# Pooling operands loaded and released at other places, and attention keys taken from the un-normalized operand

## The chip, the cores and the metric

The kernel runs as one program on the 8 cores of one Trainium2 chip, four cores to a die. The metric is the device time of one execution in microseconds (us), set by the slowest core. Times before: 1278.69 and 1300.85 us, median 1289.77 us.

## The reference, cut to what matters

Two blocks follow each other on x, 1024 tokens by 1024 features. The first block ends in

```
yB     = (multiscale_pool(uB, w_pool, pool_scale) * silu(zB)) @ w_branch_b
merged = sigmoid(gA) * yA + sigmoid(gB) * yB
x_new  = rmsnorm(x + gate_x * (merged @ w_out), final_norm_g)
```

`multiscale_pool` takes, in four groups of 256 channels, a windowed mean over 2, 4, 8 or 16 tokens less the token itself, multiplies it with a 256 by 256 matrix of the group and scales it. The second block begins with

```
h = rmsnorm(x_new, norm1_g) * (1 + scale) + shift      # the same with ctx
z = h @ w_in                                           # q, k, v and more
```

and runs a neighbourhood attention whose keys k and values v come from x_new and from 256 context tokens. For one token, h is a per-feature factor times a per-token factor (the two root-mean-squares) times the un-normalized x, plus a per-feature shift. So k can be had from h, or from the un-normalized x times the feature factor, multiplied by the token factor afterwards, plus (shift @ w_k).

## The kernel before, in words

All work is feature-major: 128 features on the partitions, tokens along the free axis. Each core owns 128 tokens and computes a window of 640 tokens (two halves of 320) and the 256 context tokens. Weights come as 101 tiles of 128 by 1024 (`wall`), two at a time in `w_raw`. For exact products each weight tile and operand is split in a high and a low float32r part (`w_hi`, `w_lo`, `xh`, `xl`), and a product is three matmuls (line 464). A unit is 24 matmuls of 320 tokens into one of two PSUM banks, `pb[0]` and `pb[1]`, used in turn; `bank_free` lets the next unit into a bank. SP issues the weight loads in a fixed order, POOL (in some stages ACT and DVE) splits each tile (lines 821 and 824). The order of every engine is written out by hand, each engine has its own block of code, and semaphores join them.

**Pooling stage.** After the last projection tile, a scan over five chunks (lines 2463 to 2492) builds the first block's attention output `oall`; its operands `f...` come on SP's queue (`f_load_*`), while POOL computes the averages (lines 866 to 889) that SP stores and reloads as `qd`. Then TensorE does 16 pooling units of two float32 matmuls (line 2516), weights straight from `w_raw`. For each unit DVE multiplies the bank with scale and silu(zB) into `yb` (line 1880), copies one element into `tick` to free the bank (line 1884), ACT makes the high part `bh` (line 1240) and DVE the low part `bl` (line 1870). `zb`, the gate operand, has room for two of its eight tiles; the next is loaded on ACT's queue when one is used up (line 1232), and ACT takes its silu (line 1219) between the groups. `yb` lies where `orstd` lies, so the root of the attention output (line 1263) waits for the last low part. Behind it stands branch B: tiles of two units (`pe_tile`), the bank of which DVE empties into `mix` (`unit_of_b`, line 1907) after ACT's sigmoid of the gate loaded by `o_load_gb` (line 1255), and the means `o_means` (line 2499).

**Key stage.** The eight `T_OUT` tiles (line 2534) give x_new in `mix`: DVE adds each unit (line 1987), ACT squares it (1340), DVE sums the squares over tiles (1996). DVE also sums and scales the context (2014, 2018, 2022), ACT and POOL split it (1363, 903). After the last tile the mean of the squares (2540) gives the token factor `z_root`; only then DVE scales the window (2004), ACT adds the shift and takes the high part (1347, 1349) and POOL the low part (910). The four key tiles (line 2544) run context, half 0, half 1; tile 0 waits for each feature tile of `xh` and `xl`. ACT evicts the banks (1375). Meanwhile DVE takes the core's own tokens from the window by flags: six steps from `mix` into `x2`, and twelve from `xh` and `xl` into `own` (`taken`, 2042). Four value tiles (line 2580) follow, then `own` is used (2596).

Of the kernel before, what the change touches and what calls it, by code (L numbers as in the profile page):

```python
# [9 lines left out]
ALU = mybir.AluOpType  # L10

P = 128
# [81 lines left out]
def build(nc, modt, modw, cond, crow, cols, mats, tabs, hmask, inv, omask, sgb, sgn, xT, ctxT, ctx2T, wall, ring,  # L94
# [3 lines left out]
    with ctx:  # L98
# [205 lines left out]
        zb, _ = at("zb", [P, 2, W], osq_at)  # L304
        osq, a = at("osq", [P, 2, W], osq_at)
        yb, _ = at("yb", [P, 2, HW], a)
        orstd, _ = at("orstd", [P, W], a)
# [8 lines left out]
        q_y = sem("q_y")  # L316
# [28 lines left out]
        scaled, _ = at("scaled", [P, 3, W], b)  # L345
# [51 lines left out]
        z_used = sem("z_used")  # L397
        dve_own = sem("dve_own")
# [35 lines left out]
        RECIPROCAL = in_turn(4, "context", "window", "window's second half")  # L434
        SQUARED = {"window": 1, "own": KT + 1, "conv": KT + 2, "residual": KT + 3, "last": 2 * KT + 3}
# [72 lines left out]
        def unit_width(t0):  # L508

            return (H, TA) if t0 < T_Q else (HW, W)  # L510

# [129 lines left out]
        def _(sp):  # L641
# [132 lines left out]
            for s in range(10):  # L774
                if T_S + 3 + s <= T_POOL:
                    weight(T_S + 3 + s)
# [7 lines left out]
            sp.wait_ge(unit_done, UNIT[T_POOL])  # L784
            for c in range(6):
# [9 lines left out]
            for t in range(T_POOL + 1, T_RING):  # L795
                weight(t)


            sp.wait_ge(own_made, 1)
# [18 lines left out]
        def _(pool):  # L818
# [74 lines left out]
            pool.wait_ge(w_split, T_POOL)  # L893
            for t in range(2):
                pool.sem_inc(w_high, 1)
                pool.sem_inc(w_split, 1)
            for t in range(T_POOL + 2, T_SV):
                split_next(t)
                if t == T_K2:

                    for k in range(KT):
                        pool.wait_ge(xh_ready, 3 * KT + k + 1)
                        nc.gpsimd.tensor_tensor(xl[:, k, T:TA], ctx_raw[:, k, :], xh[:, k, T:TA],
                                                ALU.subtract).then_inc(xl_ready, 1)
                if t == T_K2 + 1:

                    for n in range(2):
                        for k in range(KT):
                            pool.wait_ge(xh_ready, (4 + n) * KT + k + 1)
                            nc.gpsimd.tensor_tensor(xl[:, k, window_half(n)], scaled[:, k % 3, window_half(n)],  # L910
                                                    xh[:, k, window_half(n)], ALU.subtract).then_inc(xl_ready, 1)
# [16 lines left out]
        def _(act):  # L928
# [283 lines left out]
            for grp in range(2):  # L1212
                act.dma_start(zb[:, grp, :], proj_d[T_ZB + grp][:, 0:W]).then_inc(q_z[grp], 16)

            def q_silu(grp):

                for n in (2 * grp, 2 * grp + 1):
                    act.wait_ge(q_z[n % 2], 16 * (n // 2 + 1))
                    act.activation(zb[:, n % 2, :], zb[:, n % 2, :], ACT.Silu).then_inc(q_sil, 1)
# [9 lines left out]
            q_silu(0)  # L1229

            def z_load(n):
                act.dma_start(zb[:, n % 2, :], proj_d[T_ZB + n][:, 0:W]).then_inc(q_z[n % 2], 16)

            def q_gate(grp):

                for n in (2 * grp, 2 * grp + 1):
                    for half in range(2):
                        u = 2 * n + half
                        act.wait_ge(q_y, u + 1)
                        act.activation(bh[:, n, window_half(half)], yb[:, u % 2, :], ACT.Copy)\  # L1240
                           .then_inc(q_yh, 1)
                    if n + 2 < 8:
                        z_load(n + 2)
# [1687 lines left out]
```

## Time and profile before

| | |
|---|---|
| runs | 1278.69, 1300.85 us |
| profiled execution | 1300.77 us, its slowest core 7 has a span of 1299.0 us, 1.8 us lie around it |
| spans of the cores in it | 1249.5 to 1299.0 us |
| granted TensorE clock in it | 0.908 to 0.973 of full |
| busy on core 7 | TensorE 94%, VectorE (DVE) 58%, ScalarE (ACT) 34%, GpSimd (POOL) 29% |
| DMA | 230.75 MB, mean 178 GB/s |

All stretches below are microseconds from the start of core 7's span. A matmul group counts as busy from its first issue to its modelled end, so a busy TensorE may still run at a lowered clock; the granted clock stands beside it. A float32 matmul leaves two records, a float32r matmul one. Some matmul records are missing from the trace.

### The profile page before, as it was taken

How to read it: one execution, taken by the hardware profiler on the slowest of the kernel's cores; microseconds unless marked ns; L12 is line 12 of the kernel's file. 1: busy time of each engine (PE TensorE's matmuls, PEld its weight loads, DVE VectorE, ACT ScalarE, POOL GpSimd, SP SyncE). 2: the span in 40 equal slices, each digit the busy share in tenths (PEclk: the TensorE clock that was granted, in tenths of full speed). 3: DMA queues.
4: the chain of work that ended last, by engine and by line, in shares of the span. 5: the costliest groups of instructions: out<-in, count | busy, mean ns of one | idle time of the engine just before them, and what ended most of it. 6: DMA issues, size and time to landing. Idle time of an engine off the chain costs nothing.

```text
span 1299.0 us, 19097 instructions; the slowest of 8 cores (1249.5 to 1299.0 us)
## 1 busy us (share of the span) xinstructions
PE 1223.2 (94%) x7708; PEld 1125.9 (87%) x7708; DVE 755.5 (58%) x1203; ACT 440.2 (34%) x703; POOL 376.0 (29%) x221
## 2 busy tenths in 40 slices
PE   5899999999999999999999799999889998889997
PEld 1578888889999999999998589999869786789997
DVE  2675996626989777772112576662679818443311
ACT  2454211155455556532213563112261035310000
POOL 1233221134440000004652255554686711000000
PEclk9888888999999999999999888887969998888887
DMA  9962979864454666447857542333201294077760
GB/s 277 328 201 89 315 245 320 267 191 141 132 160 151 198 195 202 139 148 221 294 191 256 162 155 85 120 133 118 65 17 49 67 318 164 20 241 246 249 220 17
DMA packets 98807, 230.75 MB, mean 178 GB/s; under 512 B 8480, under 2 KB 48224, under 8 KB 93472
## 3 DMA queue, kind: packets, MB, share of 16 engines
q1 hardware_dynamic: 70640, 172.49, 43.1%
q10 hardware_dynamic: 28080, 57.04, 12.1%
q8 instruction: 61, 1.00, 0.3%
q14 instruction: 26, 0.21, 0.1%
HBM read 191.62 MB, written 37.88 MB: 177 GB/s over the span
## 4 chain that ended last, share of the span: by engine, by line
PE 79%; DVE 7%; DMA 7%; POOL 3%; ACT 2%; issue 2%; SPq 0%; ACTq 0%; DVEq 0%; POOLq 0%
PE pb L464 48%; PE g L2610 9%; PE pb L2768 4%; DMA w_raw<-in_wall 3%; PE g L2381 2%; PE g L2404 2%; DMA mod_raw<-in_modt 2%; PE g L2285 1%; PE g L2580 1%; PE g L2342 1%; POOL w_lo L824 1%; DVE x L2054 1%; DVE cv_sum L2089 1%; DMA zb<-proj_d 1%; POOL w_hi L821 1%
## 5 line engine op out<-in xcount | busy, mean ns | idle before, releaser
L464 PE MATMUL pb<-xh,w_hi 128*128 128x320 f32 (+2 forms) x1112 | 378.1, 340 | 11.8 <-POOL xl L910 4.5
L464 PE MATMUL pb<-xh,w_lo 128*128 128x320 f32 (+2 forms) x1112 | 369.5, 332 | 0.0
L464 PE MATMUL pb<-xl,w_hi 128*128 128x320 f32 (+2 forms) x1112 | 369.2, 332 | 0.0
L464 PEld LDWEIGHTS pb<-xh,w_hi 128*128 128x128 f32 x1112 | 219.7, 198 | 27.8 <-issue 7.6
L464 PEld LDWEIGHTS pb<-xh,w_lo 128*128 128x128 f32 x1112 | 220.2, 198 | 9.8 <-issue 0.5
L464 PEld LDWEIGHTS pb<-xl,w_hi 128*128 128x128 f32 x1112 | 219.9, 198 | 9.2
L821 POOL TENSOR_TENSOR w_hi<-w_raw,one 128x1024 fp32r<-128x1024 f32 x43 | 93.1, 2165 | 212.7 <-PE pb L464 145.2
L824 POOL TENSOR_TENSOR w_lo<-w_raw,w_hi 128x1024 fp32r<-128x1024 f32 x43 | 126.0, 2930 | 3.4
L1492 DVE CUSTOM_DVE_ANT_0 prod<-mod_later,crow_sb 128x1024 f32<-128x1024 f32 x56 | 83.0, 1482 | 27.2 <-DMA mod_later<-in_modw 15.0
L2610 PE MATMUL g<-f_x,r_raw 128*128 128x130 f32 (+1 forms) x704 | 94.9, 308 | 3.9 <-DVE f_x L2232 3.8
L2610 PEld LDWEIGHTS g<-f_x,r_raw 128*128 128x128 f32 x704 | 94.4, 223 | 4.4 <-DVE f_x L2232 4.4
L464 PE MATMUL pb<-bh,w_hi 128*128 128x320 f32 x256 | 85.6, 334 | 7.4 <-DVE mix L1907 4.8
L1700 DVE TENSOR_TENSOR w_lo<-w_raw,w_hi 128x1024 fp32r<-128x1024 f32 x30 | 37.9, 1263 | 89.8 <-ACT w_hi L984 89.6
L1063 ACT ACTIVATE stage<-pb 128x320 f32<-128x320 f32 x86 | 37.1, 432 | 147.9 <-PE pb L464 147.9
L464 PE MATMUL pb<-bh,w_lo 128*128 128x320 f32 x256 | 84.2, 329 | 0.0
L464 PE MATMUL pb<-bl,w_hi 128*128 128x320 f32 x256 | 84.1, 329 | 0.0
L984 ACT ACTIVATE w_hi<-w_raw 128x1024 fp32r<-128x1024 f32 x54 | 57.1, 1057 | 43.1 <-DMA w_raw<-in_wall 20.6
L836 POOL TENSOR_TENSOR w_lo<-w_raw,w_hi 128x1024 fp32r<-128x1024 f32 x14 | 35.1, 2507 | 93.8 <-ACT w_hi L984 93.8
L464 PEld LDWEIGHTS pb<-bh,w_hi 128*128 128x128 f32 x256 | 53.9, 210 | 9.0 <-issue 3.2
L861 POOL MEMSET up<- 128x8 f32 x4 | 0.2, 104 | 199.8 <-DMA pt_d<-pt 199.8
L464 PEld LDWEIGHTS pb<-bh,w_lo 128*128 128x128 f32 x256 | 53.9, 211 | 0.3
L464 PEld LDWEIGHTS pb<-bl,w_hi 128*128 128x128 f32 x256 | 53.9, 211 | 0.0
(360 smaller groups left out, 2145.7 us busy)
## 6 DMA issues: line engine op xcount, KB each, us to landing
w_raw<-in_wall SPq DMA_DIRECT2D x87, 512.0 KB, 3.9
r_raw<-in_ring SPq DMA_DIRECT2D x84, 512.0 KB, 4.9
mod_later<-in_modw SPq DMA_DIRECT2D x28, 1024.0 KB, 11.1
proj_d<-stage ACTq DMA_DIRECT2D x44, 320.0 KB, 3.2
mod_raw<-in_modt SPq DMA_DIRECT2D x8, 1024.0 KB, 15.0
w_raw<-in_wall ACTq DMA_DIRECT2D x14, 512.0 KB, 8.3
vc<-proj_d SPq DMA_DIRECT2D x9, 512.0 KB, 5.8
xin<-in_xT SPq DMA_DIRECT2D x2, 2048.0 KB, 19.9
```

What stands on the lines that cost most here:

```text
L464: mm = pe.matmul(pb[bank][:, 0:n], w[:, b, wc:wc + P], x[:, k, tokens], start=(count == 0), stop=(count == total - 1))
L821: nc.gpsimd.tensor_tensor(w_hi[:, b, :], w_raw[:, b, :], one[:, 0:1].to_broadcast([P, 1024]), ALU.mult).then_inc(w_high, 1)
L824: nc.gpsimd.tensor_tensor(w_lo[:, b, :], w_raw[:, b, :], w_hi[:, b, :], ALU.subtract).then_inc(w_split, 1)
L836: nc.gpsimd.tensor_tensor(w_lo[:, b, :], w_raw[:, b, :], w_hi[:, b, :], ALU.subtract).then_inc(w_split, 1)
L984: act.activation(w_hi[:, t % 2, :], w_raw[:, t % 2, :], ACT.Copy).then_inc(w_high, 1)
L1063: act.activation(stage[:, b, window_half(n)], pb[u % 2][:, 0:HW], ACT.Copy, scale=scale_of(t)) .then_inc(bank_free[u % 2], 1)
L1492: nc.vector.tensor_tensor_reduce(out=prod[:, :], in0=raw, in1=crow_sb[:, row, :], scale=1.0, scalar=0.0, op0=ALU.mult, op1=ALU.add, accum_ ...
L1700: nc.vector.tensor_tensor(w_lo[:, t % 2, :], w_raw[:, t % 2, :], w_hi[:, t % 2, :], ALU.subtract).then_inc(w_split, 1)
L2381: mm = pe.matmul(g[:, 2 + m % 4, CH * h:CH * h + CH], keys[:, h, :], queries[:, h, :], start=True, stop=True)
L2404: mm = pe.matmul(g[:, first, DV * (h % 2):DV * (h % 2) + DV], kt_at(p % 2)[:, 2 * d + h // 2, DK * (h % 2):DK * (h % 2) + DK], vt_at(p % 2 ...
L2610: mm = pe.matmul(bank[:, 0:n], r_raw[:, r % R_RAW, P * k:P * k + P], operand[:, k, tokens], start=begun and k == kts[0], stop=ended and k ...
L2768: mm = pe.matmul(pb[m % 2][:, 0:OWN], r_raw[:, r % R_RAW, P * (n % KT):P * (n % KT) + P], hid[:, f, :], start=(f == 0), stop=(f == FT - 1))
```

## The change

Pooling: `zb` gets room for all eight tiles (`zb_early`, `zb_late`), loaded by two transfers on ACT's queue before the scan, and ACT takes two silus behind each of the first four chunks of the scan. The two pooling weight tiles get a buffer of their own, `pool_w`, and are loaded on ACT's queue; so the first two tiles of branch B go into `w_raw` at the scan's start, and the counters of `w_raw` are stepped by DVE and by the scan's matmuls. The multiply itself frees the bank (no `tick`). `orstd` no longer shares its place with `yb`; the gate loads, the root and the squares move to earlier places in ACT's order.

Keys: ACT and DVE make high and low parts of `mix` times the feature factor tile by tile inside `T_OUT` (`raw_high`, `raw_low`), and two extra columns with the shift. DVE takes over the context's low part, and its scaling moves to tiles 4 to 6. Three key tiles run on that raw operand; DVE multiplies each bank with the token factor (`keys_scaled`), ACT scales by 0.125 and adds the shift's product (`window_keys`). The fourth key tile goes feature by feature through both halves, so that the normalized operand, which the values need, can overwrite the raw one behind it (`window_high`, `window_low`, both now 640 wide; POOL has no part of it). `own` is taken from `mix` in six steps, `x2` copied from it, and `own` normalized by itself. The values begin with the context blocks.

```diff
-        zb, _ = at("zb", [P, 2, W], osq_at)
+        zb_early, _ = at("zb_early", [P, 5, W], arena + 20 * KB)
+        zb_late, _ = at("zb_late", [P, 3, W], arena + 53 * KB)
...
+        pool_w = [at("pool_w0", [P, 1024], arena + 61 * KB)[0], at("pool_w1", [P, 1024], a)[0]]
...
-                if t in (T_POOL + 2, T_POOL + 3):
-                    sp.wait_ge(unit_done, UNIT[t - 1])
                 sp.dma_start(w_raw[:, t % 2, :], wall[t]).then_inc(w_in[t % 2], 16)
...
+            for t in range(2):
+                weight(T_POOL + 2 + t)
...
-                if t == T_K2:
-                    for k in range(KT):
-                        pool.wait_ge(xh_ready, 3 * KT + k + 1)
-                        nc.gpsimd.tensor_tensor(xl[:, k, T:TA], ctx_raw[:, k, :], xh[:, k, T:TA],
-                                                ALU.subtract).then_inc(xl_ready, 1)
...
-            for grp in range(2):
-                act.dma_start(zb[:, grp, :], proj_d[T_ZB + grp][:, 0:W]).then_inc(q_z[grp], 16)
+            zb_d = proj_d[T_ZB:T_ZB + 8, :, 0:W].rearrange("t p n -> p t n")
+            act.dma_start(zb_early[:, :, :], zb_d[:, 0:5]).then_inc(q_z[0], 16)
+            act.dma_start(zb_late[:, :, :], zb_d[:, 5:8]).then_inc(q_z[1], 16)
+            for t in range(2):
+                act.dma_start(pool_w[t][:, :], wall[T_POOL + t]).then_inc(q_w, 16)
...
-            q_silu(0)
...
+                if c < 4:
+                    q_silu(c)
...
-            for grp in range(3):
-                q_gate(grp)
-                q_silu(grp + 1)
+            o_load_gb(0)
+            q_gate(0)
             act.wait_ge(unit_done, UNIT[T_POOL] + 4)
             o_load_za(0)
+            q_gate(1)
+            o_root(0)
+            q_gate(2)
+            o_squares(1)
             q_gate(3)
-            act.wait_ge(unit_done, UNIT[T_B])
-            o_load_gb(0)
-            act.wait_ge(q_yl, 16)
-            o_root(0)
-            o_squares(1)
             for h in range(0, HEADS - 2):
...
+            def raw_high(k):
+                act.activation(xh[:, k, 0:W], mix[:, k, :], ACT.Copy, scale=both_gain[:, k:k + 1])\
+                   .then_inc(xh_ready, 1)
...
+            def window_high(k):
+                act.wait_ge(t_ready, 4 * KT + k + 1)
+                if k < KT - 1:
+                    act.wait_ge(x_used, k + 1)
+                else:
+                    act.wait_ge(unit_done, UNIT[T_K2 + 3] + 2)
+                act.activation(xh[:, k, 0:W], scaled[:, k % 3, :], ACT.Identity,
+                               bias=modx[:, 24 + k:25 + k]).then_inc(xh_ready, 1)
...
+            def window_keys(t):
+                for n in (1, 0):
+                    u = window_unit(t, n)
+                    act.wait_ge(bank_free[u % 2], u // 2 + 2)
+                act.activation(keys[:, t, 0:W], keys[:, t, 0:W], ACT.Identity, scale=0.125,
+                               bias=key_shift[:, t:t + 1])
...
+            dve.wait_ge(w_split, T_POOL)
+            for t in range(T_POOL, T_B):
+                dve.sem_inc(w_in[t % 2], 16)
+                dve.sem_inc(w_high, 1)
+                dve.sem_inc(w_split, 1)
...
-                        zb[:, n % 2, half], ALU.mult, ALU.mult).then_inc(q_y, 1)
-                    dve.wait_ge(q_y, u + 1)
-                    nc.vector.tensor_copy(tick[:, :], yb[:, u % 2, 0:1]).then_inc(bank_free[unit % 2], 1)
+                        zb_tile(n)[:, half], ALU.mult, ALU.mult).then_inc(bank_free[unit % 2], 1)
...
+            def raw_low(k):
+                    xl[:, k, 0:W], mix[:, k, :], both_gain[:, k:k + 1], xh[:, k, 0:W],
+                    ALU.mult, ALU.subtract).then_inc(xl_ready, 1)
...
+            def context_low(k):
+                dve.wait_ge(xh_ready, HIGH["context", k])
+                nc.vector.scalar_tensor_tensor(
+                    xl[:, k, T:TA], ctx_raw[:, k, :], modc[:, 24 + k:25 + k], xh[:, k, T:TA],
+                    ALU.add, ALU.subtract).then_inc(xl_ready, 1)
...
+                raw_low(t)
+                if t == 0:
+                    dve.wait_ge(xh_ready, HIGH["shift"])
+                    nc.vector.tensor_tensor(
+                        xl[:, :, W:W + 2], modx[:, 24:32].unsqueeze(2).to_broadcast([P, KT, 2]),
+                        xh[:, :, W:W + 2], ALU.subtract).then_inc(xl_ready, 1)
+                if t == 2:
                     dve.wait_ge(sq_ready, SQ1 + 1)
                     nc.vector.tensor_reduce(ctx_sum[:, :], ctx_sq[:, :, :].rearrange("p k n -> p n k"),
                                             mybir.AxisListType.X, ALU.add).then_inc(side_dve, 1)
-                if t == 5:
+                if t == 3:
                     dve.wait_ge(std_ready, ROOT["context"])
                     nc.vector.reciprocal(ctx_root[:, :], ctx_root[:, :]).then_inc(rstd_ready, 1)
-                if t == 6:
+                if t in (4, 5):
                     dve.wait_ge(rstd_ready, RECIPROCAL["context"])
-                    for k in range(KT):
-                        nc.vector.scalar_tensor_tensor(
-                            ctx_raw[:, k, :], ctx_raw[:, k, :], gain[:, 1, k:k + 1], ctx_root[:, :],
-                            ALU.mult, ALU.mult).then_inc(t_ready, 1)
+                    for k in range(KT)[rows_half(t - 4)]:
+                        context_scaled(k)
+                if t in (5, 6):
+                    for k in range(KT)[rows_half(t - 5)]:
+                        context_low(k)
...
+            def keys_scaled(t, n):
+                u = window_unit(t, n)
+                dve.wait_ge(unit_done, u + 1)
+                if n:
+                    nc.vector.tensor_scalar(key_shift[:, t:t + 1], pb[u % 2][:, HW:HW + 1], 0.125, None, ALU.mult)
+                nc.vector.tensor_tensor(keys[:, t, window_half(n)], pb[u % 2][:, 0:HW], z_root[:, window_half(n)],
+                                        ALU.mult).then_inc(bank_free[u % 2], 1)
...
+            def window_scaled(k):
+                if k >= 3:
+                    dve.wait_ge(xl_ready, NORMED + k - 3)
+                nc.vector.scalar_tensor_tensor(
+                    scaled[:, k % 3, :], mix[:, k, :], both_gain[:, k:k + 1], z_root[:, :],
+                    ALU.mult, ALU.mult).then_inc(t_ready, 1)
...
+            window_reciprocal(1, "window")
+            keys_scaled(0, 1)
+            window_reciprocal(0, "window's second half")
+            keys_scaled(0, 0)
+            taken(own, mix, range(0, 2))
+            keys_scaled(1, 1)
+            keys_scaled(1, 0)
+            taken(own, mix, range(2, 4))
+            keys_scaled(2, 1)
+            keys_scaled(2, 0)
+            for k in range(3):
+                window_scaled(k)
+            for k in range(2):
+                window_low(k)
+                window_scaled(k + 3)
+            keys_scaled(3, 1)
+            keys_scaled(3, 0)
+            for k in range(2, KT):
+                window_low(k)
+                if k + 3 < KT:
+                    window_scaled(k + 3)
+            taken(own, mix, range(4, len(PLACES)))
+            nc.vector.tensor_copy(x2[:, :, :], own[:, :, EDGE:EDGE + E]).then_inc(own_made, 1)
+            dve.wait_ge(own_made, 1)
+            taken(own_root, z_root[:, :].unsqueeze(1), range(len(PLACES)))
+            for k in range(KT):
+                v = nc.vector.scalar_tensor_tensor(own[:, k, :], own[:, k, :], both_gain[:, k:k + 1],
+                                                   own_root[:, 0, :], ALU.mult, ALU.mult)
+            chain(v)
+            chain(nc.vector.tensor_tensor(own[:, :, :], own[:, :, :],
+                                          modx[:, 24:32].unsqueeze(2).to_broadcast([P, KT, REGION]), ALU.add))
+            for m, block_of in ((0, slice(0, CH)), (1, slice(2 * CH, REGION))):
+                flag = COL["flags"] + len(PLACES) + m
+                v = nc.vector.tensor_scalar(own[:, :, block_of], own[:, :, block_of], col[:, flag:flag + 1],
+                                            None, ALU.mult)
+            v.then_inc(own_made, 1)
...
+            pe.wait_ge(w_split, T_K2 + 4)
+            for n in (1, 0):
+                u = window_unit(3, n)
+                pe.wait_ge(bank_free[u % 2], u // 2 + 1)
+            for k in range(KT):
+                for n in (1, 0):
+                    u, b = window_unit(3, n), (T_K2 + 3) % 2
+                    for i, (w, x) in enumerate(((w_hi, xh), (w_lo, xh), (w_hi, xl))):
+                        tokens = window_part[n]
+                        mm = pe.matmul(pb[u % 2][:, 0:tokens.stop - tokens.start], w[:, b, P * k:P * k + P],
+                                       x[:, k, tokens], start=(k == 0 and i == 0), stop=(k == KT - 1 and i == 2))
+                        if k == 0 and n == 1 and i == 0:
+                            mm.then_inc(w_begun, 1)
+                    if k == KT - 1:
+                        mm.then_inc(unit_done, 1)
+                if k < KT - 1:
+                    mm.then_inc(x_used, 1)
+            keys_unit(3, UNIT[T_K2 + 3] + 2, slice(T, TA))
...
+                for c in (5, 6, 0, 1, 2, 3, 4):
+                    if t == 0 and c == 6:
+                        for u in (UNIT[T_V2] - 2, UNIT[T_V2] - 1):
+                            pe.wait_ge(bank_free[u % 2], u // 2 + 2)
+                    if c == 0:
+                        pe.wait_ge(xl_ready, NORMED + 2 * t + 1)
```

## Rows read from the trace of the kernel before

**Rows 1.** Span and granted clock of the slowest core.
```profile
core 7: 1299.0 us, clock 0.909
```

**Rows 2.** Stretches: length, busy PE, PEld, DVE, ACT, POOL (records), clock, DMA share, GB/s.
```profile
705.20:752.10 46.90, 36.94 (x152) 26.72 (x152) 28.31 (x55) 23.75 (x34) 13.40 (x6) 0.93 0.57 183
760.00:910.00 150.00, 147.34 (x872) 144.93 (x871) 84.05 (x87) 42.39 (x46) 81.41 (x37) 0.81 0.36 114
883.30:937.10 53.80, 53.80 (x338) 53.47 (x338) 24.46 (x26) 9.63 (x14) 33.46 (x15) 0.87 0.26 82
937.10:970.00 32.90, 22.61 (x77) 17.98 (x77) 24.01 (x26) 22.59 (x50) 25.63 (x26) 0.64 0.08 27
970.00:1044.80 74.80, 70.94 (x402) 62.79 (x400) 65.13 (x27) 5.44 (x12) 48.82 (x12) 1.00 0.23 74
```

**Rows 3.** TensorE's waits: line, releaser, us in total, times, longest.
```profile
PE g L2540 <- DVE z_sum L1996: 5.7, 1, 5.7
PE pb L2516 <- DVE tick L1884: 5.2, 5, 1.9
PE pb L464 <- DVE mix L1907: 4.8, 2, 2.6
PE pb L464 <- POOL xl L910: 4.5, 5, 2.9
```

**Rows 4.** Chain in order of time: start, us, what.
```profile
296.42 3.52 PE pb L464 x24
...
708.62 5.51 DMA zb<-proj_d
...
735.02 6.54 DMA mix<-proj_d
```

**Rows 5.** Timeline of TensorE at the pooling stage's start: start, us, instructions.
```profile
705.23 2.42 PE L2516 MATMUL pb<-qd,w_raw 128*128 128x320 f32 x8 [1.18 <-ACT oall L1224]
```

**Rows 6.** Instructions by line, 705 to 752: busy us, mean ns, idle before.
```profile
L1870 DVE TENSOR_TENSOR bl<-yb,bh 128x320 fp32r<-128x320 f32 x16 | 8.9, 566 | 3.3 <-ACT bh L1240 3.3
L1880 DVE SCALAR_TENSOR_TENSOR yb<-pb,col,zb 128x320 f32<-128x320 f32 x16 | 8.8, 550 | 12.5 <-ACT zb L1219 9.8 <-PE pb L2516 2.1
...
L1219 ACT ACTIVATE zb<-zb 128x640 f32<-128x640 f32 x8 | 5.8, 735 | 6.2 <-DMA zb<-proj_d 6.1
...
L2499 PE MATMUL g<-osq_first,mat 128*128 128x320 f32 x8 | 2.3, 432 | 0.0
...
L1263 ACT ACT_TABLE_LOAD x1 | 1.3, 1283 | 0.0
```

**Rows 7.** Stretches of the scan, columns as in rows 2.
```profile
668.50:680.00 11.50, 11.50 (x90) 11.08 (x90) 3.31 (x8) 1.52 (x3) 4.68 (x6) 1.00 0.44 134
680.00:700.00 20.00, 20.00 (x160) 19.38 (x159) 4.57 (x12) 3.26 (x6) 6.82 (x10) 1.00 0.94 315
```

**Rows 8.** Instructions by line, 883 to 1045, columns as in rows 6.
```profile
L2054 DVE SCALAR_TENSOR_TENSOR own<-xl,col,own 128x3072 f32<-128x3072 f32 x4 | 18.7, 4683 | 0.1
...
L1996 DVE TENSOR_TENSOR z_sum<-z_sum,z_sq 128x640 f32<-128x640 f32 x7 | 9.0, 1285 | 6.7 <-ACT z_sq L1340 6.7
...
L1987 DVE SCALAR_TENSOR_TENSOR mix<-pb,modx,mix 128x320 f32<-128x320 f32 x16 | 8.5, 541 | 28.5 <-PE pb L464 23.6 <-DMA mix<-in_xT 4.8
...
L2022 DVE SCALAR_TENSOR_TENSOR ctx_raw<-ctx_raw,gain,ctx_root 128x256 f32<-128x256 f32 x8 | 7.3, 978 | 0.0
...
L2014 DVE TENSOR_REDUCE ctx_sum<-ctx_sq 128x256 f32<-128x2048 f32 x1 | 3.9, 3850 | 0.0
...
L2018 DVE RECIPROCAL ctx_root<-ctx_root 128x256 f32<-128x256 f32 x1 | 1.7, 1741 | 0.0
```

**Rows 9.** Timeline of DVE: two-input 128x640 operations beside POOL's splits and alone.
```profile
799.65 0.89 DVE L1916 SCALAR_TENSOR_TENSOR oall<-oall,col,zal 128x640 f32<-128x640 f32 x1
...
803.00 2.89 DVE L1916 SCALAR_TENSOR_TENSOR oall<-oall,col,zal 128x640 f32<-128x640 f32 x1
...
843.31 2.05 DVE L1955 TENSOR_TENSOR bl<-mix,bh 128x640 fp32r<-128x640 f32 x1 [0.88 <-ACT bh L1309]
```

More of the change, by code:

```diff
@@ L794, in _ @@
             q_load(3)
-            for t in range(T_POOL + 1, T_RING):
+            for t in range(T_B + 2, T_RING):
                 weight(t)
+            sp.wait_ge(t_ready, 5 * KT)
             sp.wait_ge(own_made, 1)
@@ L2042, in taken @@
-            def taken(dst, src, width, before, then=None):
-                whole = [n for n, p in enumerate(PLACES) if p >= before and p - before + width <= W]
+                dve.wait_ge(rstd_ready, RECIPROCAL[half])
+            def keys_scaled(t, n):
[5 more added lines that the diff above has]
+                                        ALU.mult).then_inc(bank_free[u % 2], 1)
@@ L2045, in taken @@
+            def taken(dst, src, steps):
+                whole = [n for n, p in enumerate(PLACES) if p >= CH and p - CH + REGION <= W]
                 order = whole[:1] + [n for n in range(len(PLACES)) if n != whole[0]]
-                steps = [(n, x) for n in order for x in ((src,) if then is None else (src, then))]
-                for i, (n, x) in enumerate(steps):
-                    first = PLACES[n] - before
-                    lo, hi = max(first, 0), min(first + width, W)
+                for i in steps:
+                    n = order[i]
+                    first = PLACES[n] - CH
+                    lo, hi = max(first, 0), min(first + REGION, W)
@@ L2060, in _ @@
-            dve.wait_ge(xl_ready, 6 * KT)
-            taken(x2, mix, E, 1)
-            taken(own, xh, REGION, CH, then=xl)
+                        chain(nc.vector.scalar_tensor_tensor(to, src[:, :, lo:hi], flag, to, ALU.mult, ALU.add))
+            window_reciprocal(1, "window")
[5 more added lines that the diff above has]
+            keys_scaled(1, 0)
@@ new lines, in _ @@
+            window_part = (slice(0, HW), slice(HW, W + 2))
+            for t in range(3):
+                u = UNIT[T_K2 + t]
+                pe.wait_ge(w_split, T_K2 + t + 1)
+                if t == 0:
+                    pe.wait_ge(xl_ready, LOW["context", KT - 1])
+                keys_unit(t, u, slice(T, TA)).then_inc(w_begun, 1)
+                if t == 0:
+                    pe.wait_ge(z_used, KT - 1)
+                    for n in (1, 0):
+                        mm = pe.matmul(g[:, n, 0:HW], mean_d, z_sum[:, window_half(n)], start=True, stop=True)
+                    mm.then_inc(o_st, 1)
+                    pe.wait_ge(xl_ready, LOW["raw", KT - 1])
+                for n in (1, 0):
+                    keys_unit(t, window_unit(t, n), window_part[n])
@@ L2566, in parts @@
                 return ((wh, oh), (wl, oh), (wh, ol))
-            pe.wait_ge(std_ready, ROOT["own"])
-            for u in (UNIT[T_V2] - 2, UNIT[T_V2] - 1):
-                pe.wait_ge(bank_free[u % 2], u // 2 + 2)
+            pe.wait_ge(std_ready, ROOT["window's second half"])
             for t in range(4):
```

188 lines of the change are left out of this document (84 added, 104 removed).

## The prediction, made before the run

> **What bounds the kernel now.** I read the spans first [rows 1]: core 7 ends last, and the page gives its TensorE 94% busy, so time can only come from the few places where TensorE waits, or from its clock. The table of stretches finds two such places [rows 2]. In the pooling stage, 705.2 to 752.1, TensorE is busy 36.9 of 46.9 us, and much of that is modelled busy time of matmuls held at a full bank. From the last `T_OUT` tile's end to the last value, 937.1 to 1044.8, that is 32.9 + 74.8 = 107.7 us; in its first part the granted clock is 0.64, in the second 1.00. The list of TensorE's waits names four causes [rows 3]: the sum of squares (one wait of 5.7), `tick` (5.2), the branch's `mix` (4.8) and the window's low part from POOL (4.5). The chain shows what lies behind the pooling waits [rows 4]: a `zb` load of 5.51 us and a gate load of 6.54 us, both on the path. The line view agrees: ACT's silu idles 6.1 us for `zb`, and DVE's gate multiply 9.8 us for the silu [rows 6].
>
> I work on core 7 of the profiled execution: 1300.77 us, 1299.0 of span and 1.8 around it. That is 11 us above the median of 1289.77 and level with the slower run. A saving found here I take off the median.
>
> **Pooling, ideal.** One unit is two of the eight records of 2.42 us [rows 5], four records to a unit, so 1.21 us with its bank free. Sixteen take 19.4. Two sets of means are 2.3 each [rows 6]; the branch's tile 0 is two units of 3.52 [rows 4] and one unit of tile 1 follows before the point where the stretch ends. From 705.2: 19.4 + 2.3 + 7.0 + 2.3 + 3.5 = 34.5, against 46.9: **12.3 us to gain**. DVE's work per unit falls to 0.55 + 0.57 [rows 6], 17.9 in all, under TensorE's 19.4; that hides it, and without this cover it would cost up to 1.1 a unit. `tick` goes at no further gain, being within that count.
>
> Taken off: the root's table load (1.28) and the root itself (an estimate: as long as the silu of the same 640 columns, 0.74) now stand between ACT's high parts [rows 6]. DVE waits for those and TensorE behind it; with two banks ahead, some 1.2 of the 2.0 is hidden, leaving 0.8 (bounds 0 and 2.0). The gate load now starts before group 0, more than its 6.54 us [rows 4] before the sigmoid wants it: nothing, or 4.8 [rows 3] if it came late.
>
> **Loads moved into the scan.** Six more `zb` tiles (1.97 MB), two pooling tiles and the first two tiles of branch B (1.05 MB each pair) now queue at the scan's start on ACT's queue and SP's, 4.07 MB in all, ahead of SP's scan operands and the `qd` loads. In the second part of the scan the DMA already runs at 0.94 of its time and 315 GB/s [rows 7]. At that rate the new bytes need 12.9 us; idle there are 0.56 of 11.5 us and 0.06 of 20, or 7.6. So 5.3 us of excess reach the scan at worst if the queues share, 12.9 if the new loads are served first; at best none, since the scan's later operands and `qd` have slack and the same bytes leave the next stage. I take 1.5. SP's two weight loads had waited for pooling units; now they can wait only for the split of the last tiles, which is past. The silus sit behind scan chunks in ACT's order, where ACT is busy 3.26 of 20 us [rows 7]: nothing, unless `zb` arrives late and holds the next chunk's eviction, which is the same excess. **Pooling: 12.3 - 0.8 - 1.5 = 10** (bounds -3 and 12.3).
>
> **Keys, ideal.** TensorE's own work after `T_OUT` at full clock: 1.2 for the means of the window (half of a set's 2.3 [rows 6], an estimate), four key tiles of two 3.52 units [rows 4] and a context unit of about 3.0 (six sevenths of one, an estimate), 40.2; and for the own mean and the values 40.8, the 70.9 busy in 970 to 1044.8 [rows 2] less three key tiles. Together 82.2 against 107.7: 25.5, taken as **25 us to gain**, as the raw operand is ready before the last tile ends and no longer waits for the sum, the root, the scaling, ACT and POOL in turn.
>
> **What DVE pays in `T_OUT`.** A tile is two units, 7.04 us. DVE now adds (2 x 0.54), waits for the squares (6.7/7 = 0.95), sums them (1.285) [rows 8] and makes `raw_low`, a two-input 128 x 640 operation that no row shows. The nearest rows are 0.89 with POOL idle, 2.05 behind a POOL split's end and 2.89 beside two [rows 9]. I take 2.05: POOL splits in most of this stretch, 33.5 of 53.8 us [rows 2]. That makes 5.4 of 7.04. Added once each: the reduction at tile 2 (3.85), the reciprocal at 3 (1.74), four scalings at 4 and 5 (0.98 each with POOL, 0.5 taken) and four low parts at 5 and 6 (0.5) [rows 8]. What exceeds 7.04, the two banks being full by then, holds TensorE: about 2.3, 0.2, 0.5, 2.5 and 0.2, **5.7** (0 if `raw_low` is 0.89 and hides the rest, 16 with 2.89 and 0.98).
>
> The Trainium skill, "SBUF — State Buffer", section "Who interferes with whom", speaks against this part: a DVE operation with two inputs in SBUF and a GpSimd one that reads SBUF cannot overlap at all; the later one stands until the other ends. By it `raw_low` would begin only when POOL's split ends, some 0.8 us later on six tiles by my estimate, and the gain below would be 5 us smaller.
>
> **After `T_OUT`.** One fall of the clock in such a stall, 2 us (the stage's first part ran at 0.64 behind its waits [rows 2]; bounds 0 and 4). The context keys wait for the last low part 0.6. Two steps of `own` lie between two key tiles' multiplies, 9.4 of the tile's 10.0 us at 4.68 each [rows 8]: hidden, but by little, and tile 3, which needs both banks at once, starts 1.4 late. The context unit of tile 3 needs a bank that DVE frees behind the normalized parts, 3.0. The values wait 1.0 for a split. All are estimates of order, each between 0 and twice its size. Stalls: 5.7 + 2 + 0.6 + 1.4 + 3 + 1 = 13.7. **Keys: 25 - 13.7 = 11.3** (bounds -16 and 25). Moving POOL's low parts to DVE frees POOL at no gain: its splits are ahead there anyway. `own` from `mix`, six steps for twelve, ends long before it is used, and saves nothing on the path.
>
> **Sum.** 10 + 11.3 = 21.3. From the median: **1268 us** (on the profiled execution 1279.5, on the lower run 1257.4).
>
> **The rivals.**
> A: the stalls don't appear, as DVE's work runs at its uncontended rows (0.89, 0.5) and the order suffices. 12.3 + 25 = 37.3: 1252. For it: DVE has 29 us free in the 53.8 of `T_OUT` [rows 2]. Against: the contended rows [rows 9].
> B: the change does not do what it says in the scan. The operands are asked for sooner but none comes sooner: the excess of 5.3 to 12.9 us stands ahead of the scan's own loads, so TensorE loses there what pooling gains. 21.3 + 1.5 less 5.3 to 12.9 is 17.5 to 10: 1272 to 1280. For it: 0.94 [rows 7]. Against: the stretch ahead, 0.44.
> C, slower: DVE becomes the bound from `T_OUT` to `own`. With `raw_low` at 2.89 and the context's scalings at 0.98 the tiles lose 16, the stalls repeat and the clock falls in each of six (12), and 13 follow in the key tiles: 41 lost against 25. Keys 16 slower, pooling 10 faster: 1296. It decides from the point where a tile costs DVE more than 7.04 on the average, `raw_low` at 3.7 or the like. Against: even 2.89 leaves a plain tile at 6.2.
> D: the waits go but the clock takes the gain. Between 760 and 910 the clock is 0.81 with TensorE busy 147 of 150, and it is 1.00 in the key stage, behind the idle time at its start [rows 2]. Without that idle time 0.81 could last through it: 80 us of matmuls x 0.23 = 18.6 lost. 1287. For it: core 7's mean of 0.909 [rows 1].
> The Trainium skill, "TensorE: Matmul & The Clock Gate", section "Seeing it yourself", has a peak-current limit that takes a whole die to 13/16 of its clock. The 0.81 [rows 2] agrees with that ratio; by it a stage with fewer waits may simply run slower.
>
> **How the numbers follow.** My forecast 0.42, A 0.20, B 0.16, D 0.12, C 0.10. About 2% (25.8 us) is what a measurement of this kernel can tell from no change: below 1264 is faster, above 1315.6 slower. The forecast's own range is 1255 to 1281 (the sum's bounds taken half way), so a good third of it is faster. Faster: all of A and 0.18 of the forecast, 0.38. Slower needs C at more than its price, half of it: 0.05. The rest, 0.57, is within 2%. The range goes from 1240 (A's 1252 less the 11 by which the median stands over the lower run) to 1286: beyond it lie C and half of D, and a little of A, 0.2 together.
>
> **What would show it.** Pooling: `tick` and the `zb` and gate loads gone from the waits and the chain, and the stretch from the scan's end to tile 1's second unit 35 to 37 us. Scan: TensorE's waits for its operands, the DMA share, and its length, which B would lengthen by 5. `T_OUT`: the mean of `raw_low`, with 2.05 expected, and the waits of line 464 for `mix` at tiles 2 to 6. Keys: no wait of 5.7, the first key tile right behind `T_OUT`, 937 to 1045 shortened to 96, and the clock there at 1.00. The prediction is wrong if DVE's stalls in `T_OUT` exceed 16, if the scan grows by over 8, or if the clock falls where a wait went.

## The result and the profile after

The changed kernel takes 1289.72 us (median of 43 runs, 1261.38 to 1333.7), the kernel before, run beside it, 1294.03 (42 runs). These medians take in many executions in which some cores ran at a lower clock and differ by 4.3 us; the comparison of each kernel's faster executions gives a ratio of 0.9902, interval 0.9855 to 0.995: about 12.7 us faster, 1%, where I had forecast 21.3. The predicted range ended at 1286, so the median lies outside it.

The profiled execution took 1285.74 us. Span and granted clock of core 7, then its stretches, with the columns of [rows 2]: the scan, the pooling stage to the second unit of branch B's tile 1 or a little behind it, `T_OUT`, and the key stage in two parts.

```profile
core 7: 1282.5 us, clock 0.914
```

```profile
665.80:713.30 47.50, 39.52 (x282) 37.23 (x280) 8.28 (x20) 12.14 (x20) 16.34 (x20) 0.88 0.83 255
713.30:751.90 38.60, 38.54 (x155) 30.02 (x156) 28.51 (x40) 17.56 (x26) 10.54 (x5) 0.81 0.40 129
883.60:941.90 58.30, 52.54 (x332) 51.39 (x331) 48.94 (x45) 15.49 (x24) 32.38 (x14) 0.94 0.25 78
941.90:970.00 28.10, 26.56 (x189) 25.73 (x188) 22.91 (x14) 5.32 (x9) 15.18 (x6) 1.00 0.12 38
970.00:1031.90 61.90, 57.09 (x290) 49.28 (x289) 56.64 (x54) 11.13 (x16) 25.75 (x9) 0.97 0.27 92
```

[rows 2] against these: TensorE no longer idles in the pooling stage (38.5 busy of 38.6, where 36.9 of 46.9 had been), but its clock there is 0.81 where it was 0.93. The key stage, up to the end of the last value matmul, takes 88.6 us where it took 107.7 (the last row runs on, 1.4 us further, to the first product of `own`). DVE's busy time in `T_OUT` has doubled, 24.5 to 48.9, and TensorE now idles 5.8 us there, where it idled none. And the scan, 36.8 us long in the kernel before, has 47.5 us with TensorE busy only 39.5.

TensorE's waits from the scan to the values, columns as in [rows 3]:

```profile
PE g L2556 <- DMA f<-sb_d: 6.9, 2, 6.7
PE pb L476 <- DVE mix L2013: 4.8, 3, 2.5
...
PE g L2622 <- DVE ctx_sum L2056: 2.4, 1, 2.4
PE pb L2654 <- DVE keys L2081: 2.0, 1, 2.0
PE pb L476 <- DVE xl L2027: 1.5, 1, 1.5
PE pb L2707 <- ACT vtk L1418: 1.4, 1, 1.4
```

None of the four waits of [rows 3] is left. In their place stands one that was not there, for the scan's own operands, and DVE's in `T_OUT` and the keys. The list of transfers shows where the first comes from (columns: KB each, median us from issue to landing), for the loads of chunks 3 and 4 in the kernel before and then for the scan of the changed one, both core 7:

```profile
f<-sb_d SPq DMA_DIRECT2D x2, 512.0 KB, 9.5
```

```profile
f<-vt_d SPq DMA_DIRECT2D x2, 512.0 KB, 13.9
f<-qi_d SPq DMA_DIRECT2D x2, 512.0 KB, 17.4
f<-sb_d SPq DMA_DIRECT2D x2, 512.0 KB, 19.9
...
pool_w<-in_wall ACTq DMA_DIRECT2D x2, 512.0 KB, 25.7
...
zb_late<-proj_d ACTq DMA_DIRECT2D x1, 960.0 KB, 25.2
```

The operands have three buffers, so a chunk's loads start when the chunk three before it is done and have two chunks, 2 x 7.1 us, to land. SP issues `f<-sb_d` as the last of a chunk's five loads, some 2 us into that time: 9.5 fitted, 19.9 does not. The timeline of TensorE has the wait and the clock behind it:

```profile
693.94 3.36 PE L2556 MATMUL g<-f,f 128*128 128x256 f32 x7 [6.71 <-DMA f<-sb_d]
```

```profile
680.00:690.00 10.00, 7.22 (x58) 6.83 (x56) 1.66 (x4) 5.18 (x9) 1.85 (x3) 1.00 0.97 287
690.00:695.00 5.00, 1.06 (x3) 0.89 (x4) 0.00 (x0) 0.74 (x1) 0.00 (x0) 0.57 1.02 342
695.00:700.00 5.00, 5.00 (x30) 4.46 (x29) 1.66 (x4) 0.00 (x0) 3.72 (x5) 0.74 1.01 308
700.00:705.00 5.00, 4.85 (x34) 4.43 (x33) 0.00 (x0) 1.73 (x4) 1.11 (x2) 0.89 0.98 350
705.00:710.00 5.00, 5.00 (x36) 4.88 (x36) 1.66 (x4) 0.61 (x1) 3.55 (x5) 0.81 0.22 85
```

The DMA is full (0.97 to 1.02) while TensorE waits, and nearly idle at 705, when the late transfers have landed. The granted clock falls to 0.57, a mixture of 1.2 and 2.4 GHz, and in this execution stands at 0.81 afterwards, through the pooling stage and branch B.

### The profile page after: what moved, and what is told of

It is laid out like the page before. It is cut to its first block, busy times and chain, and to the rows that moved or that the text cites. A ratio compares the mean times of both kernels' runs of the same rounds, so it can differ in the third digit from the quotient of the medians.

```text
span 1283.9 us, 19054 instructions; the slowest of 8 cores (1252.4 to 1283.9 us)
## 1 busy us (share of the span) xinstructions
PE 1214.8 (95%) x7708; PEld 1120.1 (87%) x7708; DVE 770.2 (60%) x1222; ACT 433.6 (34%) x676; POOL 341.8 (27%) x197
## 4 chain that ended last, share of the span: by engine, by line
PE 81%; DVE 9%; DMA 5%; issue 2%; POOL 1%; ACT 1%; SPq 0%; ACTq 0%; DVEq 0%; POOLq 0%
PE pb L476 50%; PE g L2721 9%; PE pb L2879 3%; PE g L2467 3%; PE g L2684 2%; PE g L2490 2%; DMA mod_raw<-in_modt 2%; PE pb L2603 2%; PE g L2371 2%; DMA f<-sb_d 1%; DVE xl L2027 1%; PE g L2428 1%; DVE cv_sum L2175 1%; DMA w_raw<-in_wall 1%; PE g L2587 1%
## 5 line engine op out<-in xcount | busy, mean ns | idle before, releaser
L476 PE MATMUL pb<-xh,w_hi 128*128 128x320 f32 (+3 forms) x1096 | 367.8, 336 | 9.3 <-DVE gain L1561 3.2
L476 PE MATMUL pb<-xh,w_lo 128*128 128x320 f32 (+3 forms) x1096 | 361.1, 330 | 0.0
L476 PE MATMUL pb<-xl,w_hi 128*128 128x320 f32 (+3 forms) x1096 | 361.1, 330 | 0.0
L476 PEld LDWEIGHTS pb<-xh,w_hi 128*128 128x128 f32 x1096 | 214.1, 195 | 21.7 <-DVE gain L1561 3.3
L476 PEld LDWEIGHTS pb<-xh,w_lo 128*128 128x128 f32 x1096 | 214.2, 195 | 9.5 <-issue 0.3
L476 PEld LDWEIGHTS pb<-xl,w_hi 128*128 128x128 f32 x1096 | 213.8, 195 | 9.1
L842 POOL TENSOR_TENSOR w_hi<-w_raw,one 128x1024 fp32r<-128x1024 f32 x43 | 87.5, 2035 | 227.6 <-PE pb L476 177.1
L845 POOL TENSOR_TENSOR w_lo<-w_raw,w_hi 128x1024 fp32r<-128x1024 f32 x43 | 120.5, 2802 | 3.4
L1515 DVE CUSTOM_DVE_ANT_0 prod<-mod_later,crow_sb 128x1024 f32<-128x1024 f32 x56 | 78.8, 1406 | 27.4 <-DMA mod_later<-in_modw 15.3
L988 ACT ACTIVATE w_hi<-w_raw 128x1024 fp32r<-128x1024 f32 x54 | 57.1, 1057 | 33.7 <-ACT stage L1067 10.3
L857 POOL TENSOR_TENSOR w_lo<-w_raw,w_hi 128x1024 fp32r<-128x1024 f32 x14 | 34.6, 2473 | 92.8 <-ACT w_hi L988 92.8
## 6 DMA issues: line engine op xcount, KB each, us to landing
mod_later<-in_modw SPq DMA_DIRECT2D x28, 1024.0 KB, 10.4
```

What stands on the lines that cost most here:

```text
L476: mm = pe.matmul(pb[bank][:, 0:n], w[:, b, wc:wc + P], x[:, k, tokens], start=(count == 0), stop=(count == total - 1))
L842: nc.gpsimd.tensor_tensor(w_hi[:, b, :], w_raw[:, b, :], one[:, 0:1].to_broadcast([P, 1024]), ALU.mult).then_inc(w_high, 1)
L845: nc.gpsimd.tensor_tensor(w_lo[:, b, :], w_raw[:, b, :], w_hi[:, b, :], ALU.subtract).then_inc(w_split, 1)
L857: nc.gpsimd.tensor_tensor(w_lo[:, b, :], w_raw[:, b, :], w_hi[:, b, :], ALU.subtract).then_inc(w_split, 1)
L988: act.activation(w_hi[:, t % 2, :], w_raw[:, t % 2, :], ACT.Copy).then_inc(w_high, 1)
L1515: nc.vector.tensor_tensor_reduce(out=prod[:, :], in0=raw, in1=crow_sb[:, row, :], scale=1.0, scalar=0.0, op0=ALU.mult, op1=ALU.add, accum_ ...
```

## The experiments

Theory L: the loads moved to the scan's start hold the scan's own operands and give back the pooling gain; DVE's work in `T_OUT`, held by POOL's splits, gives back part of the key gain. Theory C: the waits go, and the clock takes the gain. For each run the table has the lengths of six stages, median of the eight cores, in us (worked out from the starts and ends of their instructions): scan; pooling, to DVE's first product of branch B; B, to its last; A, to the first addition of `T_OUT`; `T_OUT`, to its last addition; keys and values, to the last value matmul. The clock of B is beside it.

| | scan | pooling | B (clock) | A | T_OUT | keys, values | ratio of times to before, interval |
|---|---|---|---|---|---|---|---|
| before | 36.8 | 39.2 | 60.5 (0.97) | 70.0 | 54.5 | 103.8 | |
| changed, first profile | 47.2 | 31.0 | 64.4 (0.81) | 72.5 | 60.8 | 88.1 | 0.990, 0.986 to 0.995 |
| after_again | 44.9 | 28.1 | 61.7 (0.97) | 69.6 | 60.8 | 88.1 | 0.991, 0.989 to 0.993 |
| after_third | 45.3 | 28.1 | 61.7 (0.97) | 69.8 | 60.6 | 88.1 | 0.994, 0.989 to 0.998 |
| pool_only | 47.0 | 31.0 | 64.4 (0.81) | 72.6 | 54.5 | 103.8 | |
| pool_only_again | 45.0 | 28.1 | 61.7 (0.97) | 70.0 | 54.7 | 103.9 | 0.997, 0.992 to 1.002 |
| keys_only | 36.8 | 39.8 | 59.0 (0.97) | 69.9 | 60.1 | 88.4 | 0.988, 0.972 to 1.005 |
| loads_late | 36.8 | 29.7 | 61.5 (0.97) | 69.8 | 60.5 | 88.2 | 0.980, 0.970 to 0.991 |
| loads_late_again | 36.8 | 30.2 | 61.5 (0.97) | 69.6 | 60.7 | 88.1 | 0.988, 0.985 to 0.990 |
| loads_late_third | 36.8 | 30.0 | 61.0 (0.98) | 70.0 | 60.6 | 88.1 | 0.987, 0.984 to 0.989 |
| act_high | 46.2 | 31.0 | 64.4 (0.81) | 72.8 | 54.0 | 88.3 | 0.987, 0.974 to 0.999 |
| both_fixed | 36.8 | 29.6 | 61.7 (0.97) | 69.8 | 54.0 | 88.3 | 0.982, 0.980 to 0.983 |
| sp_late | 42.5 | 28.1 | 61.6 (0.97) | 70.0 | 60.8 | 88.1 | |
| act_late | 45.4 | 28.0 | 61.7 (0.97) | 69.9 | 60.9 | 88.1 | |
| scan_gap | 48.2 | 28.1 | 60.2 (1.00) | 69.9 | 60.6 | 88.1 | |
| scan_gap_again | 48.1 | 28.1 | 60.9 (0.98) | 69.5 | 60.2 | 88.4 | 0.993, 0.991 to 0.995 |
| scan_gap_third | 47.9 | 28.1 | 61.7 (0.97) | 70.0 | 60.9 | 88.1 | |

One boundary has to be watched. `T_OUT` ends in this table with DVE's last addition. In the kernel before, DVE came to that late, because it was scaling the context (core 7, TensorE's last `T_OUT` matmul and then DVE):

```profile
936.80 0.31 PE L464 MATMUL pb<-bl,w_hi 128*128 128x320 f32 x1
```

```profile
932.80 7.29 DVE L2022 SCALAR_TENSOR_TENSOR ctx_raw<-ctx_raw,gain,ctx_root 128x256 f32<-128x256 f32 x8
940.01 1.00 DVE L1987 SCALAR_TENSOR_TENSOR mix<-pb,modx,mix 128x320 f32<-128x320 f32 x2
```

The last addition ends 3.9 us behind TensorE there, and 0.6 in the changed kernel. Cut where TensorE ends, as the prediction cut it, `T_OUT` has 50.6 us in the kernel before and 60.3 in after_again, and the rest up to the end of the values 107.7 and 88.6. The sum of the two stages is the same either way.

### Each part alone

pool_only has the hunks of the diff that touch `zb`, `pool_w`, the scan, the pooling units and branch B's loads; keys_only has all others.

Expected of pool_only:

> The pooling part alone; the key stage is that of the kernel before. Theory L (the loads moved to the scan's start take the DMA from the scan's own operands): scan 46 to 48 us as in the changed kernel against 36.8, pooling stage 31 against 39, so scan and pooling together within 3 us of before, and the whole kernel not faster. Theory C (the clock takes the gain): the scan's length matters little; branch B runs at 0.81 on every core (64 us) where it ran at 0.97 (60) on most cores before, and that is where the gain goes.

Expected of keys_only:

> The key part alone; scan and pooling are those of the kernel before. Theory L: scan 36.8, pooling 39 to 40; T_OUT 61 against 54.5, keys and values 88 against 103.8, so 9 us faster at the same clock, nearly all that the whole change gained. Theory C: the clock in branch B is again 0.97 on most cores (60 us), since pooling still waits, and the kernel is faster than the whole change by some 5 us on those cores.

The pooling part alone shortens its stage by 11.1 us (39.2 to 28.1, pool_only_again, where branch B's clock is that of before) and lengthens the scan by 8.2: 0.997, no measurable gain. In pool_only itself, at 0.81 on six cores, the balance of the first four stages is negative (215.0 against 206.5), while the medians of that session are level (1279.47 and 1279.37). Its wait, on core 6, is the one of the whole change:

```profile
PE g L2477 <- DMA f<-sb_d: 6.8, 1, 6.8
```

The key part alone leaves scan and pooling as before, costs 5.6 in `T_OUT` and gains 15.4 behind it (8.6 and 18.5 with the cut at TensorE's end), 9.8 in all. By stages that is most of what the whole change gained, as theory L expected; its ratio, 0.988 with an interval that reaches 1.005, can't tell it from no change.

### The loads in other places

loads_late spreads them:

```diff
-            for t in range(2):
-                weight(T_POOL + 2 + t)
             for c in range(6):
                 u_store(10 + c)
+                if c == 2:
+                    for t in range(2):
+                        weight(T_POOL + 2 + t)
...
-            act.dma_start(zb_late[:, :, :], zb_d[:, 5:8]).then_inc(q_z[1], 16)
-            for t in range(2):
-                act.dma_start(pool_w[t][:, :], wall[T_POOL + t]).then_inc(q_w, 16)
+            act.dma_start(pool_w[0][:, :], wall[T_POOL]).then_inc(q_w, 16)
...
-                if c < 4:
-                    q_silu(c)
+                q_silu(((0, 1), (2, 3), (4,), (), (5, 6, 7))[c])
+                if c == 2:
+                    act.dma_start(zb_late[:, :, :], zb_d[:, 5:8]).then_inc(q_z[1], 16)
+                    act.dma_start(pool_w[1][:, :], wall[T_POOL + 1]).then_inc(q_w2, 16)
```

sp_late has the first hunk alone, act_late the other two.

Expected of loads_late:

> The changed kernel with its new loads spread: branch B's two tiles behind the scan's operand loads, the last three zb tiles and the second pooling tile issued behind chunk 2 of the scan, their silus behind chunk 4. Theory L: the 6.7 us wait for the scan's operands goes, scan 37 to 39 us against 47, pooling stays at 31, so 8 to 10 us faster than the changed kernel. Theory C: the scan shortens too, but the clock falls to 0.81 as early as before and the stages behind are no faster; the whole gains less than 4. A third outcome: the late loads arrive late, pooling grows to 35 or more.

Expected of sp_late:

> The changed kernel, only branch B's two weight loads (1.05 MB, on the queue of the scan's own operands) behind those operands; zb and both pooling tiles as in the change. If the place ahead on the same queue is what holds the scan, it is 37 to 40 us; if it is the bytes of all new loads together (about 12.9 us of DMA time for 4.07 MB, of which a quarter goes), it is still 43 to 45.

Expected of act_late:

> The changed kernel, only zb's last three tiles and the second pooling tile late (1.5 MB, on ACT's queue); branch B's two weights stay ahead of the scan's operands. By the place on the queue the scan is still 44 to 47 us; by the bytes, with 1.5 MB of 4.07 gone, 41 to 43.

With all of it the scan is 36.8 again. On core 4 of loads_late_again:

```profile
657.00:693.80 36.80, 35.63 (x283) 34.40 (x281) 8.28 (x20) 10.45 (x18) 11.35 (x15) 1.00 0.96 303
693.80:724.00 30.20, 28.15 (x122) 20.73 (x123) 22.93 (x34) 18.39 (x27) 12.02 (x8) 1.00 0.57 188
```

The DMA is busier over the scan (0.96) than in the first profile of the changed kernel (0.83), and yet no matmul of the scan waits for an operand, at full clock. Pooling costs 2 us more than with the early loads. That is not a wait for the late silus, which are done at 695.6, while DVE comes to them at 711.0: DVE's first multiply may start only behind POOL's last average, and the load of that average's operand lands late in the full DMA (same core, DVE's wait, then POOL):

```profile
DVE yb L1910 <- POOL up L911: 8.3, 1, 8.3
```

```profile
691.95 0.74 POOL L902 TENSOR_TENSOR sums<-up 128x335 f32<-128x335 f32 x1 [10.61 <-DMA up<-proj_d]
```

Scan and pooling together: 67.0, against 73.0 in the changed kernel of that session and 76.0 before. Theory L is borne out: the wait for the operands is gone, and with it 6 of the 8 to 10 us that were expected (5 by the medians of that session, 1242.84 against 1247.88). How the delay divides between the two groups was not as either reading had it throughout: with branch B's weights late the scan is 42.5 (37 to 40 by the place, 43 to 45 by the bytes), with the others late 45.4 (44 to 47, or 41 to 43). Each still waits for the operands (on the slowest core of sp_late, then of act_late):

```profile
PE g L2557 <- DMA f<-sb_d: 4.0, 1, 4.0
```

```profile
PE g L2557 <- DMA f<-sb_d: 6.5, 2, 3.3
```

So the delay goes neither with the bytes nor with the place on one queue alone; what shares it out stays open. Only both together bring the loads back under two chunks.

### T_OUT

act_high lets ACT make the high part of seven weight tiles behind `raw_high`, and POOL only the low part:

```diff
+                if t + 2 <= KT:
+                    weight_high(T_OUT + t + 2)
...
+                if T_OUT + 2 <= t <= T_OUT + KT:
+                    low_next(t)
+                else:
+                    split_next(t)
```

Expected of act_high:

> The changed kernel, but in T_OUT ACT makes the weights' high part behind its own high part, so that POOL's low part starts later than raw_low. If POOL's splits hold DVE (raw_low 3.03 us in the changed kernel, ending 0.7 behind POOL's low part): raw_low falls to 0.9 to 1.2 us and T_OUT from 60.8 to 56 or 57. If raw_low is slow for another reason (its own operands), it stays at 2 to 3 us and T_OUT at 60 or more. A late split would show as TensorE waiting for w_lo at the tiles' starts.

`raw_low` by line, in the changed kernel and in act_high (core 7):

```profile
L2027 DVE SCALAR_TENSOR_TENSOR xl<-mix,both_gain,xh 128x640 fp32r<-128x640 f32 x8 | 22.2, 2773 | 1.7 <-ACT xh L1347 1.7
```

```profile
L2032 DVE SCALAR_TENSOR_TENSOR xl<-mix,both_gain,xh 128x640 fp32r<-128x640 f32 x8 | 9.1, 1140 | 1.7 <-ACT xh L1350 1.7
```

And in order of time, POOL and DVE in the changed kernel, then the same in act_high:

```profile
891.62 2.88 POOL L845 TENSOR_TENSOR w_lo<-w_raw,w_hi 128x1024 fp32r<-128x1024 f32 x1
```

```profile
892.15 3.03 DVE L2027 SCALAR_TENSOR_TENSOR xl<-mix,both_gain,xh 128x640 fp32r<-128x640 f32 x1
```

```profile
889.43 0.88 DVE L2032 SCALAR_TENSOR_TENSOR xl<-mix,both_gain,xh 128x640 fp32r<-128x640 f32 x1
```

```profile
890.40 2.42 POOL L866 TENSOR_TENSOR w_lo<-w_raw,w_hi 128x1024 fp32r<-128x1024 f32 x1 [4.62 <-ACT w_hi L991]
```

Where POOL's low part is under way, `raw_low` ends 0.68 us behind its end (895.18 against 894.50) and counts 3.03; where it starts ahead of POOL it takes 0.88. `T_OUT` falls to 54.0, more than I had expected. With the cut at TensorE's end that is 53.4, against 60.3 in the changed kernel and 50.6 in the one before, so 2.8 us of DVE's new work still show. The Trainium skill, "SBUF — State Buffer", section "Who interferes with whom", has this as a rule (of two such operations the later waits for the whole of the other); the trace agrees, with 3.03 and 0.88.

Expected of both_fixed:

> The changed kernel with the spread loads and with ACT making the weights' high part in T_OUT. If the two losses are separate they add: scan 36.8, pooling 29, T_OUT 54, keys and values 88.2, against 36.8, 39, 54.5 and 103.8 before, so 26 us less at the same clock, 1243 or so in runs where most of branch B keeps its full clock. If the clock is what limits, T_OUT's gain comes back as a lower clock behind it.

The two repairs add: 0.9816 (0.9801 to 0.9832), 1236.36 us at the median against 1259.51 in that session, 23 us where 26 had been expected. Of the versions measured this is the fastest.

### The clock

scan_gap is loads_late with six memory fills on DVE, for which TensorE waits ahead of chunk 3:

```diff
+                if c == 3:
+                    dve.wait_ge(f_omm, 4)
+                    for i in range(6):
+                        nc.vector.memset(osq[:, :, :], 0.0).then_inc(held, 1)
+                        dve.wait_ge(held, i + 1)
...
+                if c == 3:
+                    pe.wait_ge(held, 6)
```

Expected of scan_gap:

> The spread loads, but TensorE is held ahead of chunk 3 of the scan by some 6 to 7 us of memory fills on DVE, with no more DMA than in loads_late; the fills compute nothing. If the idle time itself, on all cores at once, brings the clock of 0.81 behind it, pooling and branch B run at 0.81 (31 and 64.4 us) on most cores, as in the changed kernel. If it was the crowded DMA, the clock stays at 0.97 to 1.00 there (28 to 30 and 60 to 61.7) and only the scan is 6 to 9 longer.

Expected of after_again:

> The changed kernel once more, on one chip with the two below. By the theory of the loads: scan 46 to 48, pooling 28 to 31, T_OUT 61, keys and values 88. By the theory of the clock the stretch from pooling to T_OUT runs at 0.81 on most cores, as in its first profile, and costs 10 us more on those cores than in loads_late.

Expected of scan_gap_again:

> The spread loads with TensorE held some 9 us in the scan (scan 48). If the idle time sets off the 0.81, this run has it on the same cores and stretches as the changed kernel beside it; if the crowded DMA does, it has it nowhere from pooling to T_OUT. If neither has it, the chip decides and the cause stays open.

Expected of loads_late_again:

> The spread loads without the hold: scan 37, pooling 29, 1.00 to 0.97 from pooling to T_OUT, 10 us less than the changed kernel at the same clock by the theory of the loads.

Expected of after_third:

> The changed kernel. If the stalled scan sets off the 0.81 where the chip is near its limit: 31.0 and 64.4 us for pooling and branch B on most cores here, and 28 to 30 and 60 to 62 in loads_late_third beside it. If the clock has nothing to do with the scan, both kernels show the same.

Expected of scan_gap_third:

> The spread loads with TensorE held 9 us in the scan. Goes with the changed kernel beside it if the idle time matters, with loads_late_third if the crowded DMA does.

Expected of loads_late_third:

> The spread loads without the hold: scan 37, pooling 30, branch B 60 to 62 at 0.97 or more, if a scan without a stall keeps the clock.

Expected of pool_only_again:

> The pooling part alone, with the stalled scan and the old key stage: 31.0 and 64.4 us for pooling and branch B on six of eight cores, as in its first run, if the stall decides; 28 and 60 to 62 if the session does.

In the session of pool_only, keys_only, loads_late and act_high the 0.81 in branch B went with the stalled scan: six of eight cores in the two kernels that stall, none in the two that don't. In the later sessions it went with nothing: the changed kernel, pool_only_again and scan_gap (whose TensorE idles 8.9 us in the scan) run branch B at 0.97 or 1.00. So the stall is not enough to bring the 0.81, and the change does not bring it by itself. What sets it in one session and not in the next stays open. As the cause of the missing gain theory C falls: after_again, at 0.97 to 1.00 in these stages, has the same ratio (0.991) as the first comparison. What the lower clock did cost shows in the first profile: pooling, B and A take 167.9 us there and 159.4 in after_again, 8.5 less.

## Why the prediction was wrong, step by step

By stage, with branch B and A at the clock of before (after_again against before), and with `T_OUT` ending where TensorE ends, as in the prediction:

| step | predicted | measured |
|---|---|---|
| pooling, 12.3 less 0.8 for the root | -11.5 | -11.1 |
| loads moved into the scan | +1.5 | +8.1 |
| stalls in `T_OUT`, with the fall of the clock | +7.7 | +9.7 |
| keys and values, 25 less 6.0 | -19.0 | -19.1 |
| sum | -21.3 | -12.4 |

**The step that failed is "loads moved into the scan".** It was taken at 1.5 and measured 8.1, three quarters of what is missing. Its bounds (0 and 12.9) held the truth, and the DMA at 0.94 stood in [rows 7]; the value was taken near the wrong end, "since the scan's later operands and `qd` have slack". I had not put a number on that slack. It could be had from core 7 of the kernel before: the last operands of chunks 3 and 4 were issued at 677.5 and 684.7 and took 8.6 and 10.3 us, and the chunks began at 689.7 and 696.8, so the slack was 3.6 and 1.9 us, against 12.9 us of new transfer time. loads_late settles it: with these loads elsewhere the kernel gains 1.2 to 2%, 18 us by stages (364.8 to 346.9 in sum, loads_late_again), in the place of 12.

**Pooling** was right to half a microsecond, with the root and the squares between the groups as cheap as taken. **`T_OUT`** lost 2 us more than the sum of its stalls, and by a different count: `raw_low` was 3.0 on seven tiles and not 2.05, the scalings of the context 0.41 each (1.66 for four). The paragraph of the prediction beside it, that the later of the two operations stands until the other ends, had the mechanism; the stage lost those 2 us more, and not the 5 that it gave. act_high, where the stage is 6.8 us shorter (60.8 to 54.0), shows the size of the whole, together with what POOL is spared by ACT's high part. **Keys** came out as forecast partly by luck, by errors that cancel: the first window unit starts 1.5 behind `raw_low` of the last tile (0.6 taken), tile 3 waits 2.0 for its bank (1.4 taken), because two steps of `own` took 10.3 us beside a tile of 10.0, while the context unit of tile 3 waits 1.1 where 3.0 was taken and the values 0.4 where 1.0 was.

Of the rivals B is what happened: the loads hold the scan (8.1 to 10.4, priced at 5.3 to 12.9), and its gain of 17.5 to 10 holds the measured 12.7. I gave it 0.16. A and C did not come: DVE stalls, but the key stage still gains. D's 0.81 through the key stage did not come either (1.00 and 0.97 there); the same clock showed in pooling and branch B instead, in some sessions, and the runs do not show that the change brings it. Two of the signs that the prediction had named for its being wrong came: the scan grew by over 8, and in the first profile the clock fell where a wait went, in pooling.

The level came out wrong for two more reasons. The forecast was set on a median of two runs, 4 us under that of 42; with that and the steps above it would stand at 1281, inside the range. The other 8 us to 1289.72 are the gap between 12.7, which the ratio gives, and 4.3, by which the medians differ. The 8.5 us of lower clock in the first profile are of that size; that they are the same is argued from one execution, and the kernel before has such cores too (6 and 7 at 0.80 in A).

## What to carry to other kernels

An operand made ready sooner is a transfer moved sooner: before moving it, compare the time that the stage's own loads have (buffers times the work on one) with what they take, and add the new bytes at the rate that the DMA has there. Here a later place that was still in time, loads_late, was worth some 6 us by stages over the early one. When work moves from POOL to DVE, look at when POOL's splits run; the order of two operations on the two engines decided between 0.9 and 3.0 us here.

## What was not expected of the hardware

A DMA that is full does not by itself hold TensorE: at 0.96 over the scan loads_late_again has no wait for an operand, at 0.83 the changed kernel has one of 6.7 us; which loads stood ahead made the difference. The clock of 0.81 comes to cores in pairs and for stretches (in scan_gap_third cores 4 and 5 alone, in the key stage: 97 us where the others took 88), with the same program on the other cores at 0.98 to 1.00; the sentence beside the prediction's rival D has it for a whole die, and here the measurement decides.
